# Routed spread and down bias moved ahead of the activation's transposes, expert outputs added into the residual, y stored in two halves

## The diff under test

The transposes of the weighted one-hot move from behind the `w_down` matmuls to behind the `w_gu` matmuls, ahead of the next expert's gather, into another PSUM bank; ScalarE copies `spread` between its two sigmoids. The down bias matmuls move from behind the activation's transposes to ahead of them. VectorE no longer adds into `acc`: for each of the eight results it does two `scalar_tensor_tensor` instructions (256 and 64 columns, as the two sequences have different gates) that scale by the gate and add into `x`. The zeroing of `acc` and the final pass over the eight features go away. `yT` is stored from `x` by two stores of four features each, the first when the last expert's first four features are added. The scalar that tells whether further passes are needed is loaded between the first and the second expert, and the SyncE stream issues the stores before it looks at that scalar.

```diff
--- before.py
+++ after.py
@@ -200,7 +200,6 @@
         pick = take4(3, CAP, dt=BF16)
         wpick = take4(3, CAP)
         xtok = h[:].rearrange("p k t -> p (k t)")[:, 0:D]
-        acc = take4(8, T)
         member = take4(3, NE)
         gate = take4(3, NE)
         rank = take4(3, NE)
@@ -367,8 +366,6 @@
         spread_ready = sem("spread_ready")
         sc_ps = sem("sc_ps")
         acc_ready = sem("acc_ready")
-        acc_closed = sem("acc_closed")
-        y_ready = sem("y_ready")
         sb_stored = sem("sb_stored")
         conv_stored = sem("conv_stored")
         state_stored = sem("state_stored")
@@ -417,11 +414,11 @@
             eng.wait_ge(cnt_ready, 1)
             start(0, 0, 0)
             expert(0, 0, 0, True, False)
+            most = eng.value_load(cmaxi[0:1, 0:1], min_val=0, max_val=T)
             with eng.Fori(1, NE - 1) as e:
                 expert(e, e, 0, False, False)
             expert(NE - 1, NE - 1, 0, False, True)
             finish(NE - 1, 0)
-            most = eng.value_load(cmaxi[0:1, 0:1], min_val=0, max_val=T)
             with eng.Fori(1, PASSES) as b:
                 with eng.If(most > b * CAP):
                     start(b * NE, 0, b)
@@ -485,17 +482,24 @@
 
             with sp.Fori(1, NE) as e:
                 load_expert(e, e)
+            yv = yT.rearrange("(k p) t -> p k t", p=P)
+
+            def store_y(turn):
+
+                for half in range(2):
+                    sp.wait_ge(acc_ready, turn * 8 + 4 * half + 4)
+                    sp.dma_start(yv[:, half:KD:2, :], x[:, half:KD:2, :]).then_inc(y_stored, 16)
+
+            store_y(NE - 1)
             sp.wait_ge(cnt_ready, 1)
             most = sp.value_load(cmaxi[0:1, 0:1], min_val=0, max_val=T)
-            with sp.Fori(1, PASSES) as b:
+            for b in range(1, PASSES):
                 with sp.If(most > b * CAP):
                     with sp.Fori(0, NE) as e:
                         load_expert(e, b * NE + e)
-            yv = yT.rearrange("(k p) t -> p k t", p=P)
-            for c in range(4):
-                sp.wait_ge(y_ready, 4 * (c + 1))
-                sp.dma_start(yv[:, 2 * c:2 * c + 2, :], h[:, 2 * c:2 * c + 2, :]).then_inc(y_stored, 16)
-            sp.wait_ge(y_stored, 16 * 4)
+                    store_y(b * NE + (NE - 1))
+                    sp.wait_ge(y_stored, b * 32 + 32)
+            sp.wait_ge(y_stored, 16 * 2)
             sp.wait_ge(sb_stored, 16 * 3)
             sp.wait_ge(conv_stored, 16 * 2)
             sp.wait_ge(state_stored, 16 * 2)
@@ -874,14 +878,23 @@
                     last = nc.tensor.transpose(bank[bk][:, c * P:(c + 1) * P], pairs[:, block_ // 2, block_ % 2, :], ident)
                 last.then_inc(atr_ps, 1)
 
+            def down_blocks(groups):
+                n = min(512, D // groups)
+                if groups == 1:
+                    return n, [(bank[DN + c][:, :], c * 512) for c in range(2)]
+                return n, [(bank[DN][CAP // groups * g:CAP // groups * (g + 1), 0:n], g * n) for g in range(groups)]
+
+            def down_bias(turn, groups):
+                n, blocks = down_blocks(groups)
+                pe.wait_ge(eh_down_ready, turn + 1)
+                if groups == 1:
+                    pe.wait_ge(spread_ready, turn + 1)
+                for o, c0_ in blocks:
+                    mm(o, eh[0:3 * NE, 1, 0:CAP // groups], b3[0:3 * NE, 2 * D + c0_:2 * D + c0_ + n], start=True, stop=False)
+
             def down(turn, groups):
                 m = CAP // groups
-                n = min(512, D // groups)
-                blocks = [(bank[DN + c][:, :], c * 512) for c in range(2)] if groups == 1 else [
-                    (bank[DN][m * g:m * (g + 1), 0:n], g * n) for g in range(groups)]
-                pe.wait_ge(eh_down_ready, turn + 1)
-                for o, c0_ in blocks:
-                    mm(o, eh[0:3 * NE, 1, 0:m], b3[0:3 * NE, 2 * D + c0_:2 * D + c0_ + n], start=True, stop=False)
+                n, blocks = down_blocks(groups)
                 pe.wait_ge(at_ready, turn * 2 + 2)
                 for kk in range(8):
                     if kk % 2 == 0:
@@ -894,7 +907,7 @@
 
             def turn_pick(turn):
                 for tt, (t0, n) in enumerate(TILES):
-                    last = nc.tensor.transpose(bank[X + 1][0:CAP, t0:t0 + n], wpick[0:n, tt, :], ident[0:n, 0:n])
+                    last = nc.tensor.transpose(bank[DN + 1][0:CAP, t0:t0 + n], wpick[0:n, tt, :], ident[0:n, 0:n])
                 last.then_inc(str_ps, 1)
 
             def scatter(i, turn, groups):
@@ -906,13 +919,14 @@
                     c0_ = f * P - g * (D // groups)
                     rows_ = slice(m * g, m * (g + 1))
                     if i:
-                        pe.wait_ge(acc_ready, turn * 8 + (u + 2))
+                        pe.wait_ge(acc_ready, turn * 8 + (u + 1))
                     mm(bank[SPREAD_BANKS[u]][:, 0:T], otok[rows_, c0_:c0_ + P], spread[rows_, :], start=True, stop=True).then_inc(sc_ps, 1)
 
             def start(turn, e, b):
                 n = count(pe, e)
                 pe.wait_ge(pick_ready, turn * 3 + 3)
-                pe.wait_ge(acc_ready, turn * 8 + 1)
+                if not isinstance(b, int):
+                    pe.wait_ge(acc_ready, turn * 8)
                 by_size(pe, n, b, lambda groups: (gather(turn, groups), turn_x(turn, groups)))
 
             def spread_out(i, turn, n, b):
@@ -933,18 +947,17 @@
                 if not begins:
                     spread_out(1, turn - 1, before, b)
                 by_size(pe, n, b, lambda groups: gate_up(6, 8, turn, groups))
-                pe.wait_ge(acc_ready, turn * 8 + 1)
+                if not begins:
+                    pe.wait_ge(acc_ready, turn * 8)
+                pe.wait_ge(wpick_ready, turn * 3 + 3)
+                turn_pick(turn)
                 if not ends:
                     pe.wait_ge(pick_ready, turn * 3 + 6)
                     by_size(pe, after, b, lambda groups: gather(turn + 1, groups))
-                by_size(pe, n, b, lambda groups: (turn_act(0, turn, groups), turn_act(1, turn, groups)))
+                by_size(pe, n, b, lambda groups: (down_bias(turn, groups), turn_act(0, turn, groups), turn_act(1, turn, groups)))
                 if not ends:
                     by_size(pe, after, b, lambda groups: turn_x(turn + 1, groups))
                 by_size(pe, n, b, lambda groups: down(turn, groups))
-                pe.wait_ge(wpick_ready, turn * 3 + 3)
-                if not ends:
-                    pe.wait_ge(xg_ready, turn + 2)
-                turn_pick(turn)
 
             def finish(turn, b):
                 n = count(pe, NE - 1)
@@ -1221,6 +1234,9 @@
                 for i in range(2):
                     act_.wait_ge(gc_ready, turn * 2 + (i + 1))
                     fn(sg[:, i * n:(i + 1) * n], gc[:, i * n:(i + 1) * n], ACT.Sigmoid, scale=SWIGLU_ALPHA).then_inc(sg_ready, 1)
+                    if i == 0:
+                        act_.wait_ge(str_ps, turn + 1)
+                        copy(spread, bank[7][:, 0:T]).then_inc(spread_ready, 1)
 
             def activations(turn, groups):
 
@@ -1256,8 +1272,6 @@
                 if not ends:
                     by_size(act_, after, b, lambda groups: turned(turn + 1, groups))
                 by_size(act_, n, b, lambda groups: outputs(turn, groups))
-                act_.wait_ge(str_ps, turn + 1)
-                copy(spread, bank[1][:, 0:T]).then_inc(spread_ready, 1)
 
             passes(act_, start, expert, lambda turn, b: None)
 
@@ -1596,16 +1610,19 @@
                     tt_(lc[:, h_], lc[:, h_], sg[:, h_], ALU.mult).then_inc(act_ready, 1)
 
             def add(i, turn):
-                if i == 0:
-                    v.wait_ge(acc_ready, turn * 8 + 1)
+                if i == 0 and not (isinstance(turn, int) and turn == 0):
+                    v.wait_ge(acc_ready, turn * 8)
                 for u in range(4):
                     v.wait_ge(sc_ps, turn * 8 + (4 * i + u + 1))
-                    t_ = acc[:, FEATURES[4 * i + u], :]
-                    tt_(t_, bank[SPREAD_BANKS[u]][:, 0:T], t_, ALU.add).then_inc(acc_ready, 1)
+                    f = FEATURES[4 * i + u]
+                    for cols, sq_ in SEQ:
+                        last = stt(x[:, f, cols], bank[SPREAD_BANKS[u]][:, cols], mod[:, 40 + f, sq_:sq_ + 1], x[:, f, cols], ALU.mult, ALU.add)
+                    last.then_inc(acc_ready, 1)
 
             def start(turn, e, b):
                 n = count(v, e)
                 if not isinstance(b, int):
+                    v.wait_ge(y_stored, b * 32)
                     ts(rank[:], rank[:], float(-CAP), None, ALU.add).then_inc(rank_moved, 1)
                     v.wait_ge(rank_moved, b)
                 one_hots(0, e, eh_up_ready)
@@ -1631,11 +1648,6 @@
                 add(1, turn)
 
             passes(v, start, expert, finish)
-            nc.vector.memset(cmax, 0.0).then_inc(acc_closed, 1)
-            v.wait_ge(acc_closed, 1)
```

(5 more changed lines are left out.)

## The program it belongs to

```python
def moe_ffn(h, w_router, b_router, w_gu, b_gu, w_down, b_down):
    logits = h.astype(jnp.float32) @ w_router.astype(jnp.float32) + b_router.astype(jnp.float32)
    top_val, top_idx = lax.top_k(logits, TOP_K)
    gates = jax.nn.softmax(top_val, axis=-1)
    ...
    def step(acc, blk):
        tok, gate, e = blk
        xb = h[tok]
        gu = xb @ w_gu[e] + b_gu[e]
        x_glu, x_lin = jnp.split(gu, 2, axis=-1)
        x_glu = jnp.minimum(x_glu, SWIGLU_LIMIT)
        x_lin = jnp.clip(x_lin, -SWIGLU_LIMIT, SWIGLU_LIMIT)
        act = x_glu * jax.nn.sigmoid(SWIGLU_ALPHA * x_glu) * (x_lin + 1.0)
        out = (act @ w_down[e] + b_down[e]).astype(jnp.float32) * gate[:, None]
        return acc.at[tok].add(out), None
    ...

def trunk_layer(...):
    ...
    x = x + ga1 * mix
    h2 = rmsnorm(x, g_norm2) * (1.0 + sc2) + sh2
    ff = moe_ffn(h2.reshape(bsz * s, d), w_router, b_router, w_gu, b_gu, w_down, b_down).reshape(bsz, s, d)
    x = x + ga2 * ff
    return x, k, v, conv_new, c_new, n_new, m_new
```

## Where the time went without the edit

| what | value |
|---|---|
| median of 3 runs | 1292.15 us (1292.0 to 1294.64) |
| the profiled execution's own time | 1288.81 us |
| its span in the profile | 1286.9 us |
| PE / DVE / ACT / POOL busy | 1128.0 / 378.3 / 200.6 / 46.2 us |
| page, part 4, the chain that ended last | PE 73%, DMA 14%, DVE 5%, issue 4%, ACT 2% |
| page, part 5, L1604, the 256 adds into `acc` | 110.0 us, 485 ns each |
| page, part 6, stores `yT<-h` | 4 of 320 KB, 2.2 us from issue to landing |
| page, part 3, HBM read | 451.17 MB |

### One profiled run, no edit

How to read it: one execution, slowest core, us unless ns; L and a number is a source line. 1 busy time by engine, 2 the same in 40 slices (tenths; PEclk the granted TensorE clock), 3 DMA queues, 4 the chain that set the end, 5 groups by cost and what they waited for, 6 DMA issues and landing times.

```text
span 1286.9 us, 20473 instructions
## 1 busy us (share of the span) xinstructions
PE 1128.0 (88%) x6676; PEld 508.5 (40%) x6677; DVE 378.3 (29%) x1044; ACT 200.6 (16%) x419; POOL 46.2 (4%) x28
## 2 busy tenths in 40 slices
PE   4999998967887888799999988989999999879894
PEld 0666564643232232244333444444333333224441
DVE  2133735342332222212422123123222233221233
ACT  2323242141110101101111011011111111100100
POOL 0141101020000000000000000000000000000000
PEclk9999999986998999898999999999999999989997
DMA  9963229623999999999999999989999999999991
GB/s 380 346 233 135 67 91 373 258 79 115 420 421 422 422 422 422 422 422 397 413 421 422 422 354 424 422 345 424 422 421 422 422 422 421 423 422 422 407 396 45
DMA packets 76913, 454.87 MB, mean 353 GB/s; under 512 B 9900, under 2 KB 14764, under 8 KB 24556
## 3 DMA queue, kind: packets, MB, share of 16 engines
q1 hardware_dynamic: 70336, 449.76, 85.6%
q10 hardware_dynamic: 6540, 4.60, 1.3%
HBM read 451.17 MB, written 3.17 MB: 353 GB/s over the span
## 4 chain that ended last, share of the span: by engine, by line
PE 73%; DMA 14%; DVE 5%; issue 4%; ACT 2%; SPq 1%; DVEq 0%; POOL 0%; ACTq 0%
PE psum L863 28%; PE psum L891 15%; DMA ring<-w_gu 10%; PE psum L563 6%; PE psum L910 5%; PE psum L772 3%; PE psum L832 2%; PE psum L572 2%; DMA ring<-w_down 2%; DMA ring<-w_ada 2%; PE psum L840 1%; PE psum L527 1%; PE psum L856 1%; DVE work L1589 1%; DVE work L1593 1%
## 5 line engine op out<-in xcount | busy, mean ns | idle before, releaser
L863 PE MATMUL psum<-ring,work 128*32 128x512 f32 (+2 forms) x2048 | 427.4, 616 | 28.7 <-DMA ring<-w_gu 27.9
L863 PEld LDWEIGHTS psum<-ring,work 128*32 128x32 f32 (+2 forms) x2048 | 131.5, 133 | 275.9 <-issue 202.3
L891 PE MATMUL psum<-ring,work 128*32 128x256 f32 (+2 forms) x1504 | 218.5, 478 | 9.7 <-DMA ring<-w_down 6.9
L1604 DVE TENSOR_TENSOR work<-psum,work 128x320 f32<-128x320 f32 x256 | 110.0, 485 | 228.5 <-PE psum L910 227.5
L967 ACT ACTIVATE work<-psum 128x256 f32<-128x256 f32 (+6 forms) x207 | 88.6, 445 | 356.2 <-PE psum L891 220.6
L891 PEld LDWEIGHTS psum<-ring,work 128*32 128x32 f32 (+2 forms) x1504 | 98.0, 129 | 114.9 <-issue 95.0
L1574 DVE TENSOR_SCALAR work<-csb 96x128 bf16<-96x128 f32 x64 | 15.4, 280 | 407.8 <-PE psum L863 406.9
L1223 ACT ACTIVATE work<-work 128x128 f32<-128x128 f32 (+2 forms) x64 | 25.2, 393 | 562.2 <-DVE work L1588 560.9
L563 PE MATMUL psum<-h,ring 128*128 128x320 f32 x320 | 91.3, 443 | 1.2 <-ACT h L1002 1.2
L910 PE MATMUL psum<-work 32*128 32x320 f32 (+2 forms) x512 | 82.1, 481 | 1.1 <-ACT work L967 1.0
L832 PE MATMUL psum<-work 128*32 128x256 bf16 (+4 forms) x846 | 67.2, 318 | 6.7 <-DVE work L1562 3.6
(11 more groups left out here) (212 smaller groups left out, 640.3 us busy)
## 6 DMA issues: line engine op xcount, KB each, us to landing
ring<-w_gu SPq DMA_DIRECT2D x256, 1024.0 KB, 18.9
ring<-w_down SPq DMA_DIRECT2D x128, 1024.0 KB, 17.8
ring<-w_ada SPq DMA_DIRECT2D x12, 2048.0 KB, 9.3
ring<-w_in SPq DMA_DIRECT2D x7, 2048.0 KB, 29.9
ring<-w_out SPq DMA_DIRECT2D x2, 2048.0 KB, 12.0
x<-xT SPq DMA_DIRECT2D x1, 1280.0 KB, 6.0
yT<-h SPq DMA_DIRECT2D x4, 320.0 KB, 2.2
work<-b_exp ACTq DMA_DIRECT2D x3, 384.0 KB, 16.4
```

The lines of the kernel that those rows point to most:

```text
L863: last = mm(o, xg[:, kk, 0:m], cols(ring[:, kk, :]), start=False, stop=kk == KD - 1)
L891: last = mm(o, actT[:, kk, 0:m], ring[:, GU_UNITS + kk // 2, c1_:c1_ + n], start=False, stop=kk == 7)
L1604: tt_(t_, bank[SPREAD_BANKS[u]][:, 0:T], t_, ALU.add).then_inc(acc_ready, 1)
```

## Timing with the edit

New time over old: 0.9962, so close to no change.

The changed kernel takes 1288.18 us (median of 20 runs, 1282.46 to 1291.11), the kernel before, measured along with it, 1292.74 us (20 runs, 1289.02 to 1297.34). The ratio is 0.9962 with a 95% interval of 0.9951 to 0.9972, so about 5 us less, where 17 were forecast. The profiled execution of the kernel before took 1288.81 us, 4 us under its median, and that of the changed kernel 1288.51 us, near its median. The two spans, 1286.9 and 1286.3 us, therefore differ by less than the medians.

What follows compares the result with a forecast made beforehand. The weight stream and, in large experts, TensorE were taken to set the expert stage's pace, the serial tail the end. Savings of 8 (tail), 4 (last four experts) and 5 (stream stalls) made 17 us less: 1275 us, between 1267 and 1284.

Steps and rivals of the forecast that it cites:

- The tail: Serial end after the last expert: gap, final pass and copy go, adds and last store cost more; about 8 us less.
- The large experts: Before the activation's transposes: bias and spread transposes fit into TensorE's 2.70 us wait, saving 1.7 us in each large expert.
- The small experts: Small experts, where the next gather already fills TensorE's wait: 0.5 us less counted for each.
- The last experts: Last four experts, where TensorE sets the pace: about 4 us less.
- The stalls of the weight stream: Before the last four experts, three stretches with a full ring lost about 15 us of stream; 5 us taken back.
- The other way that the prediction named: Slower adds hold up every small expert, 0.6 us in some 28, last store's code cancels tail; about 1298 us; slower 0.03.

## Looking back

### Why the prediction was wrong

**What came of it.** The change took 1292.7 us to 1288.2 us, not to 1275. What it gains, it gains in the serial tail behind the last expert: 18.45 us before, 11.4 after. The stage before it, from which 9 of the 17 forecast microseconds were to come, gave nothing and took about 2 back (7.1 less in the tail, about 5 less in all). The main cause: the new order inside the experts starts the `w_down` matmuls of the four large (one-group) experts earlier, but more of them then run while TensorE's clock is still at its lower level. In one profile each they took 63.7 us instead of 58.9. The cost was shown by taking it away. When the wait ahead of the activation's transposes was filled with bias matmuls whose results are overwritten, the granted clock over the four `w_down` parts was 1.00 instead of 0.86 to 0.90, each part took 14.00 us instead of 15.6 to 16.3, and the whole kernel 1280.5 us instead of 1288.2. Beside this stands a smaller cost: in the four-group experts the way from `w_gu` to `w_down` became up to 1.2 us longer.

**The tail: nearly right.** Forecast were 8 us less: the gap of 5.2 us, the final pass of 4.8 us and a copy of 0.5 gone, adds 1.5 and the last store 1 us slower. Measured were 7.1 less. The adds behind the last expert take 4.76 us for the eight, as estimated from the final pass (4.8). The store was mis-sized: from the last VectorE instruction to the end it is 4.65 us instead of 2.6, so 2 us more and not 1. What made the gap go is not shown. With each add into `acc` in two instructions, and the end otherwise as before, it was already down to 3.65 us.

**The large experts: the step that failed.** The prediction said that bias and spread transposes fit into TensorE's 2.70 us of waiting and so leave 1.7 us of the path in each large expert. They do fit: the activation's transposes start 3.90 us after the last `w_gu` matmul before and after. But what was to be saved behind them was counted wrong, in two ways.

- The bias matmuls were not bare cost where they stood. They ran while ScalarE copied the second half of the transposed activation (in the 30th expert copies from 1203.20 for 0.97 us, bias from 1203.38 for 1.06 us). With them gone, TensorE waits 0.2 to 0.3 us for that copy. Their 1.06 us were also a price at the lower clock (granted 0.50 there); in the changed kernel the same two matmuls take 0.59 us at 1.00. The time around a large expert's `w_down` part fell from 8.0 to between 6.9 and 7.3 us, so 0.7 to 1.1 us and not 1.7.
- The `w_down` part itself was taken to stay as it was. With the old order its four large parts sum to 58.9 us in the kernel before, 58.6 with the adds split and 60.3 with the new tail alone (adds into `x`, early scalar load, two stores, the old order); with the new order to 63.7 in the changed kernel and 62.9 where only the order was changed. That is 1.0 us more for each, which cancels the 0.7 to 1.1. In the 30th expert of the changed kernel the clock was full during the wait, at its lower level from 1206 to 1212 us, while `w_down` began at 1207.8, and full again from 1213 on. In the kernel before, the bias matmuls and only the first microsecond of `w_down` (from 1204.24) stood in the lower clock (0.50 up to 1205.20, 1.00 behind it). Whatever stands behind the wait pays: in the old order in part the bias, in the new one `w_down`. The Trainium skill, "TensorE: Matmul & The Clock Gate", Part 1, says that the lower clock is the default and activity releases it. The two kernels with the wait filled agree, with 1.00 in all eight `w_down` parts. Without filler, a wait of 1.45 us and one of 0.58 behind it still cost clock here.

**The small experts: the wrong sign.** The prediction counted 0.5 us less in each, though by its own words their next gather already fills the wait. For the same reason the spread's 0.64 us ahead of that gather are pure delay of the activation's transposes. The four-group expert behind a large one went from 3.84 to 4.56 us between `w_gu` and `w_down`, and its end did not give it back (2.26 to 2.16 us), because TensorE's idle time there is not a wait for the transposes: it only grew from 1.24 to 1.71. The 12th, 17th and 25th expert lost most, 1.0 to 1.2 us each, as the slower adds came on top; in the 12th TensorE waits 0.72 us for them ahead of the spread's transposes. Two-group experts did gain, 0.7 to 1.0 us in each of the 20th to 24th (the 20th went from 4.74 and 0.96 us to 4.65 and 0.26). This put the changed kernel's profile 1.6 us ahead at the 25th expert. Then the stream of weights sets the pace (`w_gu` of the 26th took 18.1 us instead of 15.7), and the start of the 30th is 3.7 us behind, both counted from the start of the 10th.

**The last experts.** The prediction counted about 4 us less over the last four, where its own terms (1.7, and 0.5 three times) make 3.2. From the start of the 30th expert to the last `w_down` matmul the profile shows 2.6 us more, 103.8 instead of 101.2. The `w_down` parts of the 30th and the 32nd make 2.7 of that, 16.27 and 9.63 us at granted clocks of 0.86 and 0.73 instead of 14.38 and 8.79 at 0.97 and 0.81. The 32nd is a two-group expert. From the 10th on, none to four of these lost clock in `w_down` from profile to profile, with either order, so that its 0.8 us can be scatter.

**The stalls of the weight stream.** The prediction took 5 us back from them. In the windows from 750 to 770 and from 850 to 870 us, where the stream stands behind large experts, it moved 268 and 284 GB/s instead of 314 and 335. The rule was right, that time counts only where the stream has no free piece; the time to be saved there was not there. With the wait filled, the stage from the 10th expert on is 703.8 us instead of 716.5, 2.5 of these 12.7 us in the last expert, where nothing was filled.

**The order by itself.** Put alone into the kernel before, the new order made it slower, 1294.7 against 1291.9 us (ratio 1.0025, 1.0011 to 1.0039). On top of the new tail it cost nothing (0.9962 with it, 0.9971 without, with overlapping intervals), and why is open. With the wait filled it was 1280.5 us against 1285.5 us with the old order, on two chips, with fillers of different size and with overlapping intervals (ratios 0.9916 and 0.9938). So the order may be worth something once the clock is held, but this is not shown.

**The other way that the prediction named**, slower adds that hold up every small expert, is real in a few experts only. The 1298 us given for it do not follow from its terms: 0.6 us in 28 experts are 17 us on 1292, and it names no gain against them. Adds in two instructions in the kernel before changed nothing (0.9997, 0.9981 to 1.0014), but they add 16 us of VectorE time where the change adds 45. With the real ones and the old order three of the 23 experts from the 10th on, the 12th, 17th and 25th, had 0.7 us more between `w_gu` and `w_down`. They are four-group experts with a `w_gu` part of only 8.8 to 9.9 us.

**What stays open.** The new tail alone took 1289.0 us, 2 to 5 us under the kernel before, though its tail is 6.6 us shorter. In its one profile the stage is 2.7 us longer. The large `w_down` parts make 1.4 of that, and the slower adds up to 2.2 in the three experts just named. Whether the adds or scatter of the clock took the rest of the tail's gain in the medians was not settled. The early load of the scalar for further passes was not tried alone.

### What to carry to other kernels

When an instruction is moved into a wait, ask first what it was covering in its old place, and what the engine runs next: a wait around which the clock falls is paid for by the matmuls behind it, so an earlier start can be a slower start. A duration read at the lower clock overstates what moving the instruction saves. Read the granted clock over exactly the instructions behind a wait, and try overwritten matmuls as filler before reordering. Where a stream of weights covers most of a stage, count savings only in the few experts where it stands, and take work off the serial tail, where every microsecond of it counts.

### What the runs showed of the hardware

TensorE's clock fell in all four one-group experts around short waits: one of 2.70 us and a second of up to 0.59 in the kernel before, one of 1.45 and one of up to 0.59 in the changed one. 32 matmuls of 128x512 behind them took up to 16.27 us at a granted clock of 0.86, against 14.00 at 1.00. Filling the first wait down to 0.15 us (in one kernel) or 0.43 us (in another) was enough in all eight cases, with the second wait of 0.59 us left as it was. Extra matmuls, 1.46 us of them in each of the four one-group experts, made the kernel 7.7 us faster by the medians and 6 by the ratios to the kernel before.

The clock also fell in two-group experts: `w_down` of the last one took 9.63 us at a granted clock of 0.73 in the changed kernel, 8.79 at 0.81 before, and 7.09 at 1.00 in the filled one, where nothing was filled in this expert.
